# Moving the expert choice ahead of the heads, and spacing the head groups wider, in a fused encoder block

**Profiler page.** One profiled execution on the slowest core, in us unless ns is written; L12 is line 12 of the kernel. 1 busy time (PEld: TensorE's weight loads), 2 busy tenths in 40 slices (PEclk: granted clock), 3 DMA queues, 4 the chain that ended last, 5 costly groups with the idle time before them and its releaser, 6 DMA issues.

```text
span 1756.6 us, 14485 instructions
## 1 busy us (share of the span) xinstructions
PE 1292.9 (74%) x3748; PEld 628.7 (36%) x3748; DVE 1276.1 (73%) x2671; ACT 679.8 (39%) x1913; POOL 1044.8 (59%) x1033
## 2 busy tenths in 40 slices
PE   7998877967767677887768667996777756555555
PEld 3444334643323333653423323663333311111111
DVE  1910668888656877979655877979665998988776
ACT  1322335753422434954322243974323232222221
POOL 1000256776655666777665666776665677777774
PEclk9999998999999888999888978999899976876886
DMA  9364899999999999999999999999999999999997
GB/s 324 119 244 135 306 409 409 392 409 410 409 408 410 409 395 410 390 396 409 409 409 409 409 394 393 406 388 410 409 410 409 409 409 409 409 408 407 408 409 276
DMA packets 188833, 667.00 MB, mean 380 GB/s; under 512 B 22352, under 2 KB 26832, under 8 KB 188496
## 3 DMA queue, kind: packets, MB, share of 16 engines
q0 software_dynamic: 147456, 536.94, 77.2%
q1 hardware_dynamic: 40720, 127.06, 19.3%
q10 hardware_dynamic: 576, 2.10, 0.3%
HBM read 663.91 MB, written 2.10 MB: 379 GB/s over the span
## 4 chain that ended last, share of the span: by engine, by line
DMA 39%; PE 25%; POOL 14%; ACT 8%; issue 7%; DVE 7%; SPq 0%; DVEq 0%; ACTq 0%; POOLq 0%
DMA ring<-in_peer_v,idx 29%; POOL ring L644 14%; PE acc L1517 9%; DMA ring<-in_peer_u,idx 7%; PE g L1340 4%; ACT arena L778 2%; DVE ring L1219 2%; PE g L1333 2%; PE acc L1333 2%; DMA wring<-in_w_in 1%; PE tp L1455 1%; DVE y L1236 1%; PE tp L1279 1%; PE g L1322 1%; PE g L1326 1%
## 5 line engine op out<-in xcount | busy, mean ns | idle before, releaser
L1517 PE MATMUL acc<-ring,diag 128*128 128x512 f32 x1024 | 614.3, 732 | 349.3 <-DMA ring<-in_peer_v,idx 319.4
L644 POOL DMA_INDIRECT ring<-in_peer_u,idx x512 | 524.1, 1024 | 508.8 <-DVE idx L1185 192.6
L1219 DVE CUSTOM_DVE_ANT_0 ring<-ring,g 128x1024 f32<-128x1024 f32 x500 | 604.2, 1215 | 76.2 <-DMA ring<-in_peer_u,idx 73.6
L644 POOL DMA_INDIRECT ring<-in_peer_v,idx x512 | 514.4, 1005 | 183.8 <-issue 137.9
L1517 PEld LDWEIGHTS acc<-ring,diag 128*128 128x128 f32 x1024 | 209.7, 224 | 672.2 <-issue 604.1
L1236 DVE SCALAR_TENSOR_TENSOR y<-ring,weight,y 128x1024 f32<-128x1024 f32 x196 | 251.4, 1283 | 178.1 <-DMA ring<-in_peer_v,idx 166.7
L874 ACT ACTIVATE gelu_a<-a_all 128x2 f32<-128x2 f32 x256 | 51.6, 202 | 647.3 <-DVE a_all L1219 646.7
L1340 PE MATMUL g<-wring,ta 128*128 128x512 f32 x608 | 285.5, 611 | 11.0 <-ACT ta L793 7.7
L1340 PEld LDWEIGHTS g<-wring,ta 128*128 128x128 f32 x608 | 119.8, 199 | 167.9 <-issue 149.6
L778 ACT ACTIVATE arena<-ident,conv_wT 128x128 f32<-128x128 f32 x372 | 116.7, 388 | 41.2 <-PE tp L1455 40.8
L877 ACT ACTIVATE weight<-gate,gelu_a 128x1 f32<-128x1 f32 x512 | 123.0, 287 | 8.4
(11 more groups left out here) (198 smaller groups left out, 1096.3 us busy)
## 6 DMA issues: line engine op xcount, KB each, us to landing
wring<-in_w_peer_query SPq DMA_DIRECT2D x56, 512.0 KB, 6.8
wring<-in_w_in SPq DMA_DIRECT2D x32, 512.0 KB, 8.2
wring<-in_w_mix_out SPq DMA_DIRECT2D x32, 512.0 KB, 7.1
wring<-in_w_mem_q SPq DMA_DIRECT2D x32, 512.0 KB, 7.2
wring<-in_w_mem_out SPq DMA_DIRECT2D x32, 512.0 KB, 6.8
wring<-in_w_mem_kv SPq DMA_DIRECT2D x16, 512.0 KB, 4.6
ring<-in_peer_u,idx POOLq DMA_INDIRECT x512, 10.4
ring<-in_peer_v,idx POOLq DMA_INDIRECT x512, 10.4
```

Of the source, the lines that this page charges most:

```text
L644: pool.indirect_dma_start(ring[:, number % RING, :], None, dram[table], bass.IndirectOffsetOnAxis(ap=idx[:, t % 2, s:s + 1], axis=0)) \
L1219: dve.tensor_tensor_reduce(out=ring[:, number % RING, :], in0=ring[:, number % RING, :], in1=row_of(t) if in_sbuf else g23, scale=1.0, sca ...
L1517: ins = pe.matmul(acc[:, b * 512:(b + 1) * 512], diag[:, n % DIAGS, :], ring[:, number % RING, b * 512:(b + 1) * 512], start=beat == 0, st ...
```

**Timings so far.**

| what | value |
|---|---|
| time, median of 3 runs | 1759.91 us (1757.41 to 1761.58) |
| profiled execution, its time | 1758.68 us |
| profiled execution, its span | 1756.6 us |
| PE / DVE / ACT / POOL busy | 1292.9 / 1276.1 / 679.8 / 1044.8 us |
| bytes moved, mean rate | 667.00 MB, 380 GB/s |
| the u and v rows (software queue) | 536.94 MB, 77.2% of the DMA engines' span |
| VectorE on one u row, on one v row | 1215 ns, 1283 ns |

**Reference program.**

```python
def peer_channel_mixer(hn, w_peer_query, peer_sub_keys, peer_u, peer_v):
    q = (hn @ w_peer_query).reshape(B, S, PEER_HEADS, 2, PEER_HALF_DIM)
    sub_scores = jnp.einsum('bshpd,hpnd->bshpn', q, peer_sub_keys).astype(jnp.float32)
    top_s, top_i = lax.top_k(sub_scores, PEER_TOPK)
    cand_s = top_s[..., 0, :, None] + top_s[..., 1, None, :]
    cand_i = top_i[..., 0, :, None] * PEER_N_KEYS + top_i[..., 1, None, :]
    ...
    best_s, best_pos = lax.top_k(cand_s, PEER_TOPK)
    expert_idx = jnp.take_along_axis(cand_i, best_pos, axis=-1)
    gates = jax.nn.softmax(best_s, axis=-1)
    ...
    def one_block(args):
        xb, ib, gb = args
        u = peer_u[ib]
        a = jax.nn.gelu(jnp.einsum('thkd,td->thk', u, xb), approximate=False)
        w = (a.astype(jnp.float32) * gb).astype(xb.dtype)
        v = peer_v[ib]
        return jnp.einsum('thk,thkd->td', w, v)
```

**Change tried.** Times in thirds of a beat, from the start of a tile's expert stage:

- `choice(2)` from its fifth hop on runs in thirds 6 to 22, one hop a third (before: 6 to 38, every second third).
- `choice(4)` runs its first 11 hops in thirds 25 to 35 and its other 10 in 68 to 86 (before: all in 40 to 80, every second third).
- `choice(6)` runs in 92 to 132 (before: 86 to 126).
- Groups of heads start every 8 thirds, not every 6; `attended` and the first half of `mix_out` come later by 2 thirds a group.
- The tap batches run from third 34 to 84 (before: 36 to 84).

```diff
 FRONT = 34
+GROUP_THIRDS = 8
 
@@ attention(tile, groups, at)
     for n in range(groups):
-        steps += placed(tile, at + 6 * n, *zip((0, 1, 2, 3, 4, 6, 7, 8, 9, 10), group_steps(n)))
-    return steps + placed(tile, at + 6 * groups, (5, ("attended",)), (6, ("turn", "attention")),
+        steps += placed(tile, at + GROUP_THIRDS * n, *zip((0, 1, 2, 3, 4, 6, 7, 8, 9, 10), group_steps(n)))
+    return steps + placed(tile, at + GROUP_THIRDS * groups, (5, ("attended",)), (6, ("turn", "attention")),
                           (7, ("keep", "attention")), *chunks("mix_out", 8, 10, 11, 13))
@@ plan(t)
-    first_hops = choice(2)[:4]
-    steps += spaced(0, 0, 1, first_hops) + placed(0, 5, (0, ("sub_save", 1)))
-    steps += spaced(0, 6, 2, choice(2)[4:])
-    steps += spaced(0, 40, 2, choice(4)) + spaced(0, 86, 2, choice(6))
+    steps += spaced(0, 0, 1, choice(2)[:4]) + placed(0, 5, (0, ("sub_save", 1)))
+    steps += spaced(0, 6, 1, choice(2)[4:])
+    steps += spaced(0, 25, 1, choice(4)[:11]) + spaced(0, 68, 2, choice(4)[11:]) + spaced(0, 92, 2, choice(6))
     if t + 1 < TILES:
         steps += front(1, 2) + attention(1, GROUPS[t + 1], FRONT + 2)
-        steps += convolution(1, range(BATCHES), FRONT + 2, 84)
+        steps += convolution(1, range(BATCHES), FRONT, 84)
```

**Estimate beforehand.** The prediction took the kernel to be bound by its DMA at 409 GB/s. From 1759.9 us it took 5.5 us won back under the heads and added 1 us of new loss: 1755.4 us, range 1750 to 1763 us.

**Effect.** Change in run time: +0.44%.

The changed kernel takes 1768.56 us (median of 6 runs, 1766.49 to 1771.98) against 1760.01 us for the kernel before (6 runs): ratio 1.0044, 95% interval 1.0029 to 1.0058. It is 8.5 us slower.

A forecast was written before the change was run, and what follows sets the result against it.

The forecast's parts named there:

- The DMA is the bound, and no byte is added: Whole kernel: DMA moves 409 GB/s outside a few stretches; the change can only win back or make short stretches.
- The moved hops fit, at a cost of 1 us: Choice hops up to third 35: most fit the 7 us free of 25 at 1065 us; 1 us new loss.
- What doesn't fit only makes VectorE's backlog last longer: After VectorE's stall in third 10: the backlog lasts longer, put at 1 us of new loss on three tiles.
- Wider groups and the emptied choice win back 5.5 of 7.6 us: Next tile's heads and taps: heads thinned by a quarter, VectorE freed of choice(4); about 5.5 of 7.6 us lost comes back.
- Nothing comes from choice(6) and the last tile: Choice(6) and last tile: no cost, as the indices are published well before their rows are fetched.
- The way to the other side: some 4 us lost in each of three tiles, near 1768 us: Tiles 0 to 2, before the heads: dense hops overrun the 11-place ring's slack; half of 7.6 us regained; slower 0.14.
- the backlog of the 8.98 us wait for the latents: VectorE's stall in third 10, 8.98 us: its backlog would not be worked off by third 25.

**Why the prediction was wrong.**

It forecast 1755.4 us, 4.5 us faster; measured were 1768.6 us, 8.5 us slower. The main cause, shown: the first 11 hops of choice(4) stand at one a third in thirds 25 to 35 and give VectorE more work than the DMA's pace leaves room for. With those hops alone put back to every second third from 40 on, the changed kernel took 1761.61 us against 1761.79 for the kernel before; moved just as dense to thirds 40 to 50, they cost 0.5% as well (1770.7 us). In the kernel before, the later choices moved as in the change, with choice(2), heads and taps left alone, gave 1777.05 against 1761.53 us.

- *The DMA is the bound, and no byte is added.* Right outside the dips: 667.00 MB in both, 409 GB/s, and the sum of the dips grew by 10.0 us in tiles 0 to 2 and shrank by 1.1 in the last, for 8.7 us of span. In the dips the DMA waits for GpSimd's next fetch.
- *The moved hops fit, at a cost of 1 us.* This is the step that failed; they cost about 8. The room was read from the wrong stretch. The prediction took the 7 us of 25 that VectorE had free from 1065 to 1090 us. Of these 6.4 us were waits for rows, most of them while weights had half of the DMA (1.92 of 4.08 MB from 1065 to 1075 us). The hops run behind that: from 1080 us on no weights moved in either kernel. There the DMA brings a row in 524,288 bytes / 409 GB/s = 1.28 us, four rows in three thirds, so twelve thirds in 20.5 us. Before, VectorE took 21.2 us for them and stood idle for 2.6 us; the hops of choice(2) that left these thirds freed 2.1 us. The 11 hops bring 10.3 us (start to start in the trace: 0.9, 2.1, 0.8, 1.1, 0.7, 0.7, 1.6, 0.7, 0.8, 0.4 and 0.6 us; the dearest is the one with index search and replacement for four sets). 10.3 - 2.1 - 2.6 = 5.6 us too much, and the twelve thirds grew by 5.1 us, from 21.2 to 26.3 us. All of this could have been added up from the trace of before.
- *What doesn't fit only makes VectorE's backlog last longer.* In part: of the 4.7 us by which VectorE was late at third 36 of tile 2, against the kernel with the hops put back, about 3 stayed. It caught up by using rows that were ahead, and under the heads GpSimd can't put them back (next point).
- *Wider groups and the emptied choice win back 5.5 of 7.6 us.* This step failed too: nothing came back. With wider groups and earlier taps alone the kernel took 1.0005 (0.9996 to 1.0014) of the time before. They move the dip rather than fill it: in tile 2 the stretches ahead come to 406 and 408 GB/s, the one at 1165 us falls from 410 to 390. The premise was that the fetches wait there for TensorE's v rows, 7.8 us from 1080 to 1180 us. But 5.8 of these are one stand that ends at 1085.85 us, ahead of the heads. In the kernel before, from 1140 to 1165 us, where 371 GB/s were moved, GpSimd's idle times are these:

```profile
POOL ring L644 <- issue: 5.5, 18, 0.3
```

  That is 18 pauses of 0.30 us with nothing waited for ("issue"), and not one wait for a ring place. From 715 to 740 and from 740 to 765 us no pause is longer than 0.3 us either; only from 315 to 340 us are there three waits for TensorE, 1.5 us in all. The rate is GpSimd's own: a fetch every 1.37, 1.40 and 1.47 us where 377, 386 and 371 GB/s were moved (715, 740 and 1140 us), against the DMA's 1.28 us. Where the fetches wait for neither TensorE nor VectorE, freeing these wins nothing back. Where the fetches did wait, a freer VectorE brought nothing either: with the later choices moved and choice(2) left as it was, it was busy only 17.9 us of 25 from 1140 to 1165 us, the fetches waited 4.4 us for TensorE's rows, and the DMA moved 347 GB/s.
- *Nothing comes from choice(6) and the last tile.* Right: with only the 11 hops put back, the kernel is as fast as before although the second half of choice(4) and choice(6) are still later; the last tile's dips are 2.1 us before and 0.9 after.
- *The way to the other side: some 4 us lost in each of three tiles, near 1768 us.* The time came out there and the overrun by the eleven dense hops is its core, but the first link was wrong: it isn't the backlog of the 8.98 us wait for the latents. In the changed kernel VectorE had worked that off and was waiting for rows again ahead of third 25:

```profile
1068.72 1.28 DVE L1236 SCALAR_TENSOR_TENSOR y<-ring,weight,y 128x1024 f32<-128x1024 f32 x1 [3.28 <-DMA ring<-in_peer_v,idx]
```

  And the dense choice(2) right behind the wait for the latents cost nothing alone (1761.06 against 1761.53 us). Together with the moved choice(4) it even saves 7 us: with heads and taps of before, all choices moved lose 8.2 us, and with choice(2) left as it was 15.5 us. The dense choice(2) is over before the 11 hops begin.

For the price of the hops the Trainium skill bears on this: "VectorE: DVE Perf Modes", in the section on the TRN2 errata for SBUF-source ops, gives an fp32 tensor_tensor of N columns as (N + 151) / 0.96 ns, which is 691 ns for 512 columns. The trace agrees: the 512-column steps of these hops take 0.68 to 0.69 us.

What stays open is the last link, from the late VectorE to the 3 us a tile. In the kernels with the same hops and other heads, taps, place or choice(2), GpSimd waits for ring places behind the hops, 9.6 to 24.1 us more than before over tiles 0 to 2. In the changed kernel these waits grew by only 2.7 us, and longer fetches make up the other 4.7 us. Whether the dense hops lengthened them (see the last section) or this one profile shows chance is not settled. Nor is whether the wide groups have a small gain in one tile that another loses.

**What to carry to other kernels.**

Before moving work into "free" thirds of a paced schedule, add up one engine's work over exactly those thirds and compare it with what the bounding resource takes for them; idle time read from a neighbouring stretch with other traffic says nothing. A density above that pace costs even if the engine catches up later, because the catching up is paid from the buffer, and here the fetches behind it had no slack to fill it again. And look at what the fetches wait for in the stretch that is to be relieved, in that very stretch and not in a window around it: taking work off VectorE or TensorE is worth nothing where the fetches wait for neither.

**What was not expected of the hardware.**

GpSimd's own pace of issuing is a limit nearly as near as the DMA. In the changed kernel's timeline the fetches follow each other like this (start, duration, idle before):

```profile
1097.14 0.93 POOL L644 DMA_INDIRECT ring<-in_peer_u,idx  x1 [0.30 <-issue]
1098.38 0.94 POOL L644 DMA_INDIRECT ring<-in_peer_v,idx  x1 [0.30 <-issue]
1099.62 2.05 POOL L644 DMA_INDIRECT ring<-in_peer_v,idx  x1 [0.30 <-issue]
1101.98 0.94 POOL L644 DMA_INDIRECT ring<-in_peer_u,idx  x1 [0.30 <-issue]
```

A fetch takes 0.93 us and 0.30 us pass before the next, and about one in ten (107 of 1024) is longer than 1.15 us, up to 2.7. The page's means are 1033 ns for the u and 1002 ns for the v fetches, with the 0.30 us 1.32 us a row, and the DMA needs 1.28 us for it. So where only rows are fetched, ahead of and under the heads, GpSimd can't build up a reserve even if every place is free: with the 11 hops put back, it has only 7 rows ahead at third 36, and 11 at third 24, behind the weights. This is also why a lateness of a few microseconds isn't made good there.

The long fetches are as many in the kernel before (104), and in both kernels they fall only where VectorE works. Where VectorE was busy for less than a quarter of a fetch's first 0.94 us, not one of 164 fetches was longer than 1.15 us before, and not one of 171 after. Where it was busy throughout, 90 of 567 were before, and 86 of 540 after. No run here separates the two engines, but it would be one way by which a fuller VectorE slows the fetches.

The DMA held 409 to 410 GB/s from HBM over long stretches, with rows of 4 KB. The Trainium skill's "DMA: Bandwidth & Descriptors" measures, in its Bandwidth section, 425 GB/s for a 16 MB transfer on one core with its neighbour idle; the trace's plateau is 4% under that.
